# Prompt rows on seven cores, sample rows on one, and three K pairs inside the first conditioning units

## The chip, the cores and the metric

The kernel runs on one Trainium2 chip, as one program on 8 of its cores. Each core has its own inputs and writes its own rows of the outputs; the cores exchange nothing. The time is device microseconds (us) of the slowest core, the median of several executions. The kernel is written by hand in Bass: one instruction stream for each engine, held together by semaphores. In the text PE is TensorE, DVE VectorE, ACT ScalarE, POOL GpSimd and SP SyncE.

## The reference

Two layers, run on 512 prompt rows and, with the same weights, on 32 sample rows that have a past of 512 cached rows. All of it is fp32.

```
h = rmsnorm(x) * (1 + scale) + shift              # shift, scale, gate = silu(c) @ w_ada + b_ada
# layer 0
qa, ka, va, cq, ckv, kpe, gate = split(h @ w_in)  # 1024, 1024, 1024, 512, 512, 64, 2048 wide
A, 8 heads: w = softmax(q1 k1) - lam * softmax(q2 k2);  o_a = w @ va      # q, k halves of 64
B, 8 heads: q_lat = (cq @ w_uq) @ w_uk;  p = softmax(q_lat ckv + rope(cq @ w_uqr) kpe)
            o_b = (p @ ckv) @ w_uv
x = x + gate_ada * ((concat(o_a, o_b) * silu(gate)) @ w_out)
# layer 1
u, gate = split(h1 @ w_in_pool);  d = trailing_mean(u) - u       # windows 2, 4, 8, 16
x = x + gate_ada * (((d @ w_grp) * scale * silu(gate)) @ w_out_pool)
y = rmsnorm(x)
```

A query reads every key whose chunk of 64 frames is not later than its own. The sample's keys are its cache followed by its own 32 rows. Besides y, the new k, v, ckv and kpe rows and the last 15 pool rows are outputs. D is 2048, so KT = 16 tiles of 128 along the contraction.

## The kernel before

**Who does what.** Each core owns 64 prompt rows. It computes them with a halo of 16 rows ahead of them (for the pool windows), and beside them all 32 sample rows: M = 112 rows of its own. Keys and values are needed for all rows, so each core computes K, V and the latent (C) for R = 544 rows: 32 sample and 512 prompt rows. The sample's work is the same on all cores.

**Units.** All weights are read once, as units of 512 KB (128 partitions by 1024 columns, `UNIT`), in the order of the list `UNITS`. SP issues them into 11 slots of SBUF (`SLOTS`, buffer `w_raw`); a slot is loaded again when TensorE has finished the unit in it (`unit_done`). There are 452 units. Most kinds are split: ScalarE rounds a unit to `w_hi` (L1116) and VectorE makes the rest `w_lo` (L1333); a product then is three matmuls for each 128 weights, h_hi by w_hi, h_lo by w_hi and h_hi by w_lo. A split is placed in ScalarE's and VectorE's order up to `LEAD` = 8 units ahead of its use, with `HIGH` = 4 buffers of w_hi, by `plan_ahead`. The conditioning ("ada") units and the sample's caches are not split.

**The order** of all work is one list, `STEPS`, which `build_schedule` writes; each engine walks through it and does its part of each step, in order, waiting where a semaphore says so. Behind a waiting instruction its whole engine stands. In `build_schedule`, `unit(kind, chunk, part)` is one weight unit, `expand(a)` is the turn of one 512-wide piece of the conditioning into columns (`modT` on PE, `mod` on DVE), and `add("h", j=j)` makes four of the 16 tiles of h.

**The stages.**
1. 64 ada units for scale and shift of layer 0: first all scale pieces (`SCALE0`), then all shift pieces (`SHIFT0`). An ada unit is four groups of matmuls of 256 columns with 32 rows each. x (transposed, 4.46 MB) is loaded after the units named in `X_AFTER`. DVE scales x by 1/rms and (1 + scale) (`xscale`, L1393) and later adds the shift and forms `h_hi`, `h_lo` (L1401). The first units of K0 and K1 stand near the end.
2. The projections. K, V, C and P are "wide": for each 128 output features, all 544 rows stream past the weights. 544 columns don't fit one PSUM bank, so each 128 weights are loaded for two matmuls of 272 columns in two banks. Two chunks are in flight. Between them stand q, cq and gate units (rows of the core's own 112, 512 columns a matmul) and 9 chunks of late ada units. V and C are turned into rows by `rowsT` on PE.
3. Attention. 22 softmaxes: 8 "dp" (type A, prompt), 4 "ds" (type A, sample, two heads each, over the cache), 2 "ms" and 8 "mp" (type B, sample and prompt). The cache comes as units of its own (kc, vc, ccT, kpc, ccR). For each one: scores into a pair of banks, the maximum (`most`, L1467), exp on ScalarE (`pd`, `pm`, L1223 and L1227), weights turned on PE, values. Two pairs of banks alternate by `f.nth`, so that a score waits only for the exp of the softmax two before it: `pe.wait_ge(exped, f.nth - 1)`. Between them `fill(i)` puts other units.
4. Output projection, norm 1, pool mixer, output projection and the final norm, all on the core's 112 rows, all split.

## Time and profile before

| | |
|---|---|
| median of 3 executions | 999.37 us (998.97 to 1015.71) |
| profiled execution, own time | 1001.27 us |
| its span, slowest core (core 4) | 999.7 us |
| spans of all cores | 989.8 to 999.7 us |
| mean granted TensorE clock by core | 0.916 to 0.945 |
| TensorE busy, of core 4 | 890.7 us, 89% |
| VectorE, ScalarE busy | 445.7 and 388.8 us |
| DMA | 249.19 MB, mean 249 GB/s |
| first K product starts | 126.3 us |
| first score starts | 519.0 us |

The span is from the first to the last instruction of the core; the own time holds a little more. The granted clock is a share of 2.4 GHz. All cores run the same stream, so one core stands for all. Busy shares are averages over stages with different limits.

### The profile page before, as it was taken

The page shows a single profiled execution, that of the slowest core. Times are in us where ns is not written, and L with a number is a line of the kernel's source. Part 1 is how long each engine was busy: PE and PEld are TensorE (multiplying, and loading weights), DVE is VectorE, ACT ScalarE, POOL GpSimd, SP SyncE. Part 2 cuts the span into 40 slices and gives each one's busy share as a digit, 9 for nine tenths or more (in the row PEclk, how much of TensorE's full clock was granted, in tenths as well). Part 3 has the DMA queues.
Part 4 walks back from the last instruction along what each step waited for, and adds up shares of the span by engine and source line. Part 5 has one row for each costly group of instructions (what it writes and reads, how often), then busy time and mean ns, then how long its engine had stood idle before and what let it go on. Part 6 is the DMA issues. An engine that isn't in the chain of part 4 may idle for free.

```text
span 999.7 us, 16867 instructions; the slowest of 8 cores (989.8 to 999.7 us)
## 1 busy us (share of the span) xinstructions
PE 890.7 (89%) x6046; PEld 680.1 (68%) x6046; DVE 445.7 (45%) x622; ACT 388.8 (39%) x601; POOL 19.6 (2%) x40
## 2 busy tenths in 40 slices
PE   3477699999999999999998999999989949999894
PEld 0122288898898888898884877655668636777662
DVE  0044464242333353343325022133534757888785
ACT  0132254233323543233213132132324746777663
POOL 2000000000000000000010000000000000000000
PEclk9996599999999999999997797889999979999998
DMA  8999995598788677578567585752967967999992
GB/s 247 330 341 322 339 303 169 179 289 266 229 249 271 216 246 279 174 269 283 183 222 242 182 267 199 237 170 79 302 210 226 285 193 232 329 332 334 333 325 87
DMA packets 68484, 249.19 MB, mean 249 GB/s; under 512 B 8519, under 2 KB 8584, under 8 KB 67511
## 3 DMA queue, kind: packets, MB, share of 16 engines
q1 hardware_dynamic: 66756, 242.47, 74.2%
q0 software_dynamic: 1648, 5.65, 2.0%
q8 instruction: 51, 0.84, 0.3%
q14 instruction: 29, 0.24, 0.1%
HBM read 245.74 MB, written 2.34 MB: 248 GB/s over the span
## 4 chain that ended last, share of the span: by engine, by line
PE 75%; DMA 12%; DVE 4%; ACT 3%; issue 3%; SPq 2%; DVEq 0%; ACTq 0%
PE banks L791 72%; DMA w_raw<-in_weights 12%; SPq L724 2%; DVE w_lo L1333 1%; ACT w_hi L1116 1%; PE banks L803 1%; PE banks L875 1%; PE banks L1028 0%; PE banks L896 0%; DVE h_lo L1401 0%; DVE pd L1513 0%; DVE h_t L1566 0%; DVE h_t L1571 0%; ACT L1288 0%; DVE ckv_p L1430 0%
## 5 line engine op out<-in xcount | busy, mean ns | idle before, releaser
L1333 DVE TENSOR_TENSOR w_lo<-w_raw,w_hi 128x1024 fp32r<-128x1024 f32 x233 | 279.1, 1223 | 202.1 <-ACT w_hi L1116 200.7
L1116 ACT ACTIVATE w_hi<-w_raw 128x1024 fp32r<-128x1024 f32 x233 | 240.9, 1055 | 157.0 <-DMA w_raw<-in_weights 81.0
L791 PE MATMUL banks<-w_raw,cond 128*32 128x256 f32 x1536 | 121.4, 452 | 49.3 <-DMA w_raw<-in_weights 49.0
L791 PE MATMUL banks<-h_hi,w_hi 128*128 128x272 f32 (+1 forms) x672 | 141.5, 292 | 1.0 <-DVE w_lo L1333 1.0
L791 PE MATMUL banks<-h_lo,w_hi 128*128 128x272 f32 (+1 forms) x672 | 139.7, 289 | 0.0
L791 PE MATMUL banks<-h_hi,w_lo 128*128 128x272 f32 (+1 forms) x672 | 138.7, 288 | 0.0
L791 PEld LDWEIGHTS banks<-w_raw,cond 128*32 128x32 f32 x1536 | 46.9, 119 | 113.4 <-issue 93.0
L791 PEld LDWEIGHTS banks<-h_hi,w_hi 128*128 128x128 f32 (+1 forms) x672 | 106.7, 188 | 5.4 <-issue 2.8
L791 PE MATMUL banks<-w_hi,h_hi 128*112 128x512 f32 x240 | 99.2, 413 | 12.4 <-DVE h_lo L1579 8.8
L791 PEld LDWEIGHTS banks<-h_lo,w_hi 128*128 128x128 f32 (+1 forms) x672 | 105.6, 187 | 0.0
L791 PEld LDWEIGHTS banks<-h_hi,w_lo 128*128 128x128 f32 (+1 forms) x672 | 105.2, 187 | 0.0
L791 PE MATMUL banks<-w_hi,h_lo 128*112 128x512 f32 x240 | 96.2, 401 | 0.0
L791 PE MATMUL banks<-w_lo,h_hi 128*112 128x512 f32 x240 | 95.7, 399 | 0.0
L791 PEld LDWEIGHTS banks<-w_hi,h_hi 128*112 128x112 f32 x240 | 42.6, 178 | 28.8 <-issue 18.0
L791 PEld LDWEIGHTS banks<-w_hi,h_lo 128*112 128x112 f32 x240 | 42.7, 178 | 14.2
L791 PEld LDWEIGHTS banks<-w_lo,h_hi 128*112 128x112 f32 x240 | 43.0, 179 | 10.8
L1123 ACT ACTIVATE ada_rows<-banks 128x256 f32<-128x256 f32 x24 | 9.0, 374 | 85.1 <-PE banks L791 85.1
L791 PEld LDWEIGHTS banks<-c_sel,ada_rows 128*128 128x128 f32 x192 | 28.3, 225 | 14.7 <-issue 14.5
L1345 DVE TENSOR_TENSOR mod<-banks,c_biasT 128x8 f32<-128x8 f32 x24 | 3.9, 163 | 65.6 <-PE banks L791 65.4
L791 PE MATMUL banks<-ckvT,qlp 128*80 128x512 f32 x64 | 32.6, 657 | 0.0
L791 PE MATMUL banks<-c_sel,ada_rows 128*128 128x2 f32 x192 | 29.9, 278 | 2.9 <-ACT ada_rows L1123 2.9
L791 PE MATMUL banks<-w_hi,y_hi 128*112 128x512 f32 x64 | 25.9, 405 | 5.2 <-DVE w_lo L1333 5.2
(278 smaller groups left out, 935.0 us busy)
## 6 DMA issues: line engine op xcount, KB each, us to landing
w_raw<-in_weights SPq DMA_DIRECT2D x452, 512.0 KB, 8.7
xT<-in_xT SPq DMA_DIRECT2D x4, 1088.0 KB, 23.8
x<-in_x_rows POOLq DMA_DIRECT2D x1, 896.0 KB, 5.8
scale_b<-in_scale_pool POOLq DMA_DIRECT2D x1, 896.0 KB, 6.7
gfin_b<-in_gfin POOLq DMA_DIRECT2D x1, 896.0 KB, 10.6
out_y<-x SPq DMA_DIRECT2D x4, 224.0 KB, 2.6
out_k<-kT POOLq DMA_DIRECT2D x8, 56.0 KB, 4.2
out_v<-v_p POOLq DMA_DIRECT2D x1, 320.0 KB, 3.2
```

What stands on the lines that cost most here:

```text
L724: sp.dma_start(raw[:, s.slot], i["weights"][s.unit]).then_inc(raw_in[s.slot], 16)
L791: return pe.matmul(out, lhsT, rhs, start=start, stop=stop)
L803: m = pe.transpose(PS[0:width, s.lane, q * n_rows:(q + 1) * n_rows], src[:, q * width:(q + 1) * width], c["ident"][0:n_rows, 0:n_rows])
L875: m = pe.transpose(PS[:, 4, j * P:(j + 1) * P], vT[:, BLOCKS[j + 1]], c["ident"][:])
L1116: act.activation(hi[:, w.high], raw[:, w.slot], ACT.Copy).then_inc(w_upper, 1)
L1123: act.activation(ada_rows[:, s.nth % 2, :], PS[:, s.bank, 0:AW], ACT.Copy).then_inc(row_free[s.bank], 1)
L1333: dve.tensor_tensor(lo[:, w.slot], raw[:, w.slot], hi[:, w.high].bitcast(F32), ALU.subtract).then_inc(w_lower, 1)
L1345: ins = dve.tensor_tensor(mod[:, which, ks, :], PS[:, s.bank, 0:8].rearrange("p (k g) -> p k g", g=2), c["biasT"][:, which, ks][:, :, None ...
```

## The change

**Rows.** The cores divide up. Seven of them (`PROMPT_CORES`) own prompt rows, 74 each (`OWN`), with a halo of 15: M = 89. The eighth takes the sample rows alone. All eight still run one and the same stream, on different inputs. Keys and values are computed for R = 512 rows, and 32 more keys (`EXTRA`) come from inputs, so a score has NK = 544 keys on every core. What the sample core's keys hold beyond its own rows (its cache) comes as inputs `given_k`, `given_v`, `given_c`, `given_cT`, `given_p`; on every core these are loaded and added to what is computed, and on the prompt cores they are zeros. They are 6.16 MB on POOL's queue right after h of j = 3, and 0.8 MB with the rope tables ahead of attention. VectorE adds them as it takes the products out of PSUM, K among them, which ScalarE did before.

**Wide products.** 512 rows fit one bank: each 128 weights meet one matmul of 512 columns. A wide chunk is now 256 features wide in two banks ("K pair"), with four units instead of two. The number of matmuls of 512 columns is 1008, as many as there were pairs of 272.

**The first stage.** SCALE0 and SHIFT0 pieces alternate by j. After each pair of them h of that j is made, and then the unit j of three K pairs, K0, K1 and K2 (`WIDE_BANKS`), is multiplied while the next ada units arrive. So 9 units of K stand inside the ada units, and the last three (K0, K1, K2 with j = 3) follow h of j = 3, behind one more chunk of ada units. x is 4.19 MB and is loaded ahead of all weights. The scale step (`xscale`) and the addition of the shift are now both in the step h: 4 scale passes, 4 shift passes and 4 subtractions, each of 128 by 512, for each j.

**Attention.** 16 softmaxes, 8 dp and 8 mp. A type A score fills four banks (two halves of 64 features by two halves of 272 keys), a type B score two. They always are the same banks, so a score waits for the exp of the softmax right before it. Weights are turned and multiplied in 5 blocks of keys (`KB`). The kinds kc, vc, ccT, kpc and ccR are gone. There are 439 units.

**Small things.** The conditioning has one column instead of two (`modT`, `mod`), and the gate rows are spread by `gateb` alone.

```
-HALO = 16
-NQ = HALO + OWN
-M = NS + NQ
-R = NS + NP
-HALF = R // 2
+PROMPT_CORES = CORES - 1
+OWN = -(-NP // PROMPT_CORES)
+HALO = 15
+M = HALO + OWN
+R = 512
+EXTRA = 32
+NK = R + EXTRA
+HALF = NK // 2
...
+    for j in range(4):
         for p in range(8):
-            unit("ada", a, p)
-            if 0 <= 8 * j + p - 12 < KT:
-                add("square", k=8 * j + p - 12)
-            if 8 * j + p == 29:
-                add("rstd")
-            if p == 2 and j:
-                expand(SCALE0[j - 1])
-    early = {(3, 3): ("K", 0), (3, 6): ("K", 1)}
-    for j, a in enumerate(SHIFT0):
+            unit("ada", SCALE0[j], p)
+            if j == 0:
+                add("square", k=2 * p)
+                add("square", k=2 * p + 1)
+            if j and p == 2:
+                expand(SHIFT0[j - 1])
+                add("h", j=j - 1)
+            if j and p == 7:
+                unit("K", 0, j - 1)
+        if j == 0:
+            add("rstd")
         for p in range(8):
-            unit("ada", a, p)
+            unit("ada", SHIFT0[j], p)
             if p == 2:
-                expand(SCALE0[-1] if j == 0 else SHIFT0[j - 1])
-                if j:
-                    add("h", j=j - 1)
-            if p >= 3 and 5 * j + p - 3 < KT:
-                add("xscale", k=5 * j + p - 3)
-            if (j, p) in early:
-                unit(*early[j, p], 0)
+                expand(SCALE0[j])
+            if j and p == 3:
+                unit("K", 1, j - 1)
+            if j and p == 7:
+                unit("K", 2, j - 1)
+    for n_g, go in enumerate(chunks.pop()):
+        go()
+        if n_g == 2:
+            expand(SHIFT0[3])
+            add("h", j=3)
+    for i in range(3):
+        unit("K", i, 3)
...
-                        pool.wait_ge(wide_free, s.wide)
-                        pool.dma_start(o["k"][s.chunk - 1], kT[:, s.chunk - 1, 0:M]).then_inc(out_done, 16)
+                if s.kind == "h" and s.j == 3:
+                    pool.wait_ge(h_ready, KT)
+                    for k in range(K_PAIRS):
+                        pool.dma_start(kT[:, 2 * k:2 * k + 2], i["given_k"][:, 2 * k:2 * k + 2]).then_inc(given_k_in[k], 16)
+                    pool.dma_start(given_c[:], i["given_c"][:, 0:QT]).then_inc(given_c_in, 16)
+                    pool.dma_start(ckv_p[:, QT], i["given_c"][:, QT]).then_inc(given_c_in, 16)
+                    for b in range(KB):
+                        pool.dma_start(v_p[:, b], i["given_v"][:, b]).then_inc(given_v_in, 16)
+                elif s.kind == "K" and s.last:
...
@@ -853,30 +803,28 @@
                         m = mm(dst, a_lo[:, at, 0:M], wh[:, ws], False, k == n_k - 1)
                     m.then_inc(unit_done, 1)
                 elif s.kind in WIDE_KINDS:
-                    b = 2 * (s.wide % 2)
-                    if s.first and s.wide >= 2:
-                        pe.wait_ge(wide_free, s.wide - 1)
+                    if s.first:
+                        if 3 <= s.wide < 5:
+                            pe.wait_ge(k_free, s.wide - 2)
+                        elif s.wide == 5:
+                            pe.wait_ge(k_free, K_PAIRS)
+                        elif s.wide > 5:
+                            pe.wait_ge(wide_free, s.wide - 5)
                     n_k = KT // PARTS[s.kind]
-                    width = UNIT // n_k
+                    width = DQK if s.kind == "P" else P
                     for kk in range(n_k):
                         k = n_k * s.part + kk
-                        if s.wide <= 1:
+                        if s.wide == 0:
                             pe.wait_ge(h_ready, k + 1)
-                        ws = slice(kk * width, (kk + 1) * width)
-                        for n, (w, h) in enumerate(((wh, h_hi), (wh, h_lo), (wl, h_hi))):
-                            for a in range(2):
-                                m = mm(PS[0:width, b + a, 0:HALF], w[:, ws], h[:, k, a * HALF:(a + 1) * HALF],
-                                       k == 0 and n == 0, k == KT - 1 and n == 2)
+                        for e in range(UNIT // (n_k * width)):
+                            at = kk * (UNIT // n_k) + e * width
+                            for n, (w, h) in enumerate(((wh, h_hi), (wh, h_lo), (wl, h_hi))):
+                                m = mm(PS[0:width, s.bank + e, :], w[:, at:at + width], h[:, k, :], k == 0 and n == 0, k == KT - 1 and n == 2)
...
@@ -953,120 +892,62 @@
                     m.then_inc(unit_done, 1)
                 elif s.kind == "scores":
                     f = s.soft
-                    if f.nth >= 2:
-                        pe.wait_ge(exped, f.nth - 1)
-                    if f.nth < 2:
-                        pe.wait_ge(wide_free, n_wide)
...
+                elif s.kind == "h":
+                    ks = range(4 * s.j, 4 * s.j + 4)
+                    for k in ks:
+                        dve.scalar_tensor_tensor(out=xT[:, k], in0=xT[:, k], scalar=aff[:, 0, k:k + 1], in1=rstd[:],
+                                                 op0=ALU.mult, op1=ALU.mult).then_inc(x_scaled, 1)
+                    for k in ks:
+                        dve.wait_ge(x_scaled, k + 1)
+                        dve.scalar_tensor_tensor(out=xT[:, k], in0=row_mask[:], scalar=mod[:, 0, k:k + 1], in1=xT[:, k],
+                                                 op0=ALU.mult, op1=ALU.add).then_inc(x_shifted, 1)
+                    for k in ks:
+                        dve.wait_ge(x_shifted, k + 1)
+                        dve.wait_ge(h_upper, k + 1)
+                        dve.tensor_tensor(h_lo[:, k], xT[:, k], h_hi[:, k].bitcast(F32), ALU.subtract).then_inc(h_ready, 1)
+                elif s.kind == "K" and s.last:
+                    dve.wait_ge(given_k_in[s.chunk], 16)
                     for e in range(2):
```

(The line that adds the given keys follows in the step of K, as one addition for each bank.)

VectorE, around the first h step, before. `mod` is the conditioning in columns, `xT` x transposed, `h_lo` the low part of h; scaling passes of x stand ahead of it, and the first split comes at row 69:

```order
36 L1393 SCALAR_TENSOR_TENSOR xT<-xT,aff,rstd 128x512
37 L1393 SCALAR_TENSOR_TENSOR xT<-xT,aff,rstd 128x32
38 L1393 SCALAR_TENSOR_TENSOR xT<-xT,aff,rstd 128x512
39 L1345 TENSOR_TENSOR mod<-banks,c_biasT 128x8 [waits lane_done7]
40 L1351 MEMSET lam_w 1x1 [waits lane_free7]
41 L1401 SCALAR_TENSOR_TENSOR h_lo<-xT,mod,h_hi 128x32 [waits h_upper,x_scaled]
42 L1401 SCALAR_TENSOR_TENSOR h_lo<-xT,mod,h_hi 128x512
43 L1401 SCALAR_TENSOR_TENSOR h_lo<-xT,mod,h_hi 128x32 [waits h_upper,x_scaled]
44 L1401 SCALAR_TENSOR_TENSOR h_lo<-xT,mod,h_hi 128x512
45 L1401 SCALAR_TENSOR_TENSOR h_lo<-xT,mod,h_hi 128x32 [waits h_upper,x_scaled]
46 L1401 SCALAR_TENSOR_TENSOR h_lo<-xT,mod,h_hi 128x512
47 L1401 SCALAR_TENSOR_TENSOR h_lo<-xT,mod,h_hi 128x32 [waits h_upper,x_scaled]
```

VectorE, around the first h step, in the changed kernel:

```order
17 L1183 TENSOR_TENSOR mod<-banks,c_biasT 128x4 [waits dve_step,lane_done7,early_in]
18 L1186 SCALAR_TENSOR_TENSOR aff<-mod,c_gnorm 128x4 [waits lane_free7]
19 L1170 TENSOR_TENSOR w_lo<-w_raw,w_hi 128x1024 [waits dve_step,w_upper]
20 L1183 TENSOR_TENSOR mod<-banks,c_biasT 128x4 [waits lane_done7]
21 L1221 SCALAR_TENSOR_TENSOR xT<-xT,aff,rstd 128x512 [waits lane_free7]
22 L1221 SCALAR_TENSOR_TENSOR xT<-xT,aff,rstd 128x512 x3
23 L1225 SCALAR_TENSOR_TENSOR xT<-row_mask,mod,xT 128x512 [waits x_scaled] x4
24 L1230 TENSOR_TENSOR h_lo<-xT,h_hi 128x512 [waits x_shifted,h_upper] x4
25 L1170 TENSOR_TENSOR w_lo<-w_raw,w_hi 128x1024 [waits w_upper] x2
```

Here the split of the first K unit (`w_lo`) stands ahead of `mod` and of the scaling passes, and the scaling passes stand between `mod` and the first `h_lo`, where before there were none left.

TensorE, at the first two scores, before. `kT`, `qT` are keys and queries, `maskk`, `maskq` add the mask; then follow uqr units and the turns of ckv:

```order
1770 L791 MATMUL banks<-kT,qT 80x512 [waits wide_free,lane_free7]
1771 L791 MATMUL banks<-maskk,maskq 80x512
1772 L791 MATMUL banks<-kT,qT 80x512
1773 L791 MATMUL banks<-maskk,maskq 80x512
1774 L791 MATMUL banks<-kT,qT 80x512 [waits wide_free,lane_free7]
1775 L791 MATMUL banks<-maskk,maskq 80x512
1776 L791 MATMUL banks<-kT,qT 80x512
1777 L791 MATMUL banks<-maskk,maskq 80x512
1778 L791 MATMUL banks<-w_raw,cqT 112x512 [waits raw_in2,row_free5,lane_free7]
1779 L791 MATMUL banks<-w_raw,cqT 112x512
1780 L791 MATMUL banks<-w_raw,cqT 112x512 [waits raw_in3]
1781 L791 MATMUL banks<-w_raw,cqT 112x512
```

TensorE, at the first two scores, in the changed kernel:

```order
1688 L740 MATMUL banks<-kT,qT 89x272 [waits k_free,wide_free,lane_free4,lane_free7]
1689 L740 MATMUL banks<-maskk,maskq 89x272
1690 L740 MATMUL banks<-kT,qT 89x272
1691 L740 MATMUL banks<-maskk,maskq 89x272
1692 L740 MATMUL banks<-kT,qT 89x272
1693 L740 MATMUL banks<-maskk,maskq 89x272
1694 L740 MATMUL banks<-kT,qT 89x272
1695 L740 MATMUL banks<-maskk,maskq 89x272
1696 L740 MATMUL banks<-kT,qT 89x272 [waits exped]
1697 L740 MATMUL banks<-maskk,maskq 89x272
1698 L740 MATMUL banks<-kT,qT 89x272
1699 L740 MATMUL banks<-maskk,maskq 89x272
```

Each score has eight matmuls of 272 columns in place of four of 512, and the second score now waits for `exped`, with all of TensorE's later work behind it.

## Rows read from the trace of the kernel before

**Rows 1.** the chain that ended last, by engine (page part 4)
```profile
PE 75%; DMA 12%; DVE 4%; ACT 3%; issue 3%; SPq 2%; DVEq 0%; ACTq 0%
```

**Rows 2.** busy time by stretch: us, PE, PEld, DVE, ACT, POOL, granted clock, DMA, GB/s
```profile
0.00:126.30 126.30, 74.01 (x541) 27.28 (x541) 38.82 (x89) 25.46 (x47) 7.05 (x17) 0.84 0.97 316
126.30:519.00 392.70, 387.34 (x3124) 349.10 (x3121) 145.67 (x177) 136.91 (x203) 3.77 (x7) 0.99 0.73 239
519.00:765.00 246.00, 227.97 (x1523) 161.45 (x1524) 86.36 (x172) 73.66 (x169) 5.66 (x10) 0.89 0.64 209
530.00:555.00 25.00, 19.90 (x93) 12.68 (x94) 9.66 (x22) 8.40 (x24) 0.54 (x1) 0.68 0.54 194
765.00:999.70 234.70, 201.35 (x865) 142.26 (x863) 174.82 (x187) 152.76 (x182) 3.12 (x6) 0.95 0.85 272
```

**Rows 3.** timeline of TensorE: start, length, form; pairs of 272, then 512
```profile
402.57 0.42 PE L791 MATMUL banks<-h_lo,w_hi 128*128 128x272 f32 x2
...
408.07 0.41 PE L791 MATMUL banks<-h_hi,w_lo 128*128 128x272 f32 x2
408.32 0.40 PE L791 MATMUL banks<-w_hi,h_hi 128*112 128x512 f32 x1
...
410.86 0.39 PE L791 MATMUL banks<-w_hi,h_lo 128*112 128x512 f32 x1
```

**Rows 4.** timeline of TensorE, modT rows in the ada units
```profile
68.75 0.59 PE L791 MATMUL banks<-c_sel,ada_rows 128*128 128x2 f32 x2
...
95.14 0.37 PE L791 MATMUL banks<-c_sel,ada_rows 128*128 128x2 f32 x1
...
107.75 0.37 PE L791 MATMUL banks<-c_sel,ada_rows 128*128 128x2 f32 x1
```

**Rows 5.** timeline of ScalarE at the first split
```profile
122.03 1.06 ACT L1116 ACTIVATE w_hi<-w_raw 128x1024 fp32r<-128x1024 f32 x1 [8.40 <-DMA w_raw<-in_weights]
```

**Rows 6.** groups of VectorE by form: count, busy us, mean ns, idle before
```profile
L1333 DVE TENSOR_TENSOR w_lo<-w_raw,w_hi 128x1024 fp32r<-128x1024 f32 x233 | 279.1, 1223 | 202.1 <-ACT w_hi L1116 200.7 <-DVE pg L1589 0.5 <-DVE mod L1345 0.2
...
L1393 DVE SCALAR_TENSOR_TENSOR xT<-xT,aff,rstd 128x512 f32<-128x512 f32 x16 | 12.0, 747 | 0.0
...
L1467 DVE TENSOR_REDUCE st<-banks 80x2 f32<-80x1024 f32 x8 | 9.8, 1221 | 23.6 <-PE banks L791 23.6
```

**Rows 7.** timeline of TensorE: first K product; eight late ada units
```profile
126.28 0.60 PE L791 MATMUL banks<-h_hi,w_hi 128*128 128x272 f32 x1
...
129.17 0.31 PE L791 MATMUL banks<-h_hi,w_hi 128*128 128x272 f32 x1
...
525.32 3.66 PE L791 MATMUL banks<-w_raw,cond 128*32 128x256 f32 x64
```

**Rows 8.** timeline of TensorE: the sample's softmaxes, and one type B score
```profile
604.27 0.48 PE L791 MATMUL banks<-comb_s,ps 128*128 128x64 f32 x3
...
609.77 0.49 PE L1028 MATMUL banks<-c_ident,pd 80*128 80x80 f32 x4
612.75 0.60 PE L791 MATMUL banks<-ckvT,qls 128*128 128x32 f32 x2 [2.49 <-issue]
...
627.65 0.63 PE L791 MATMUL banks<-w_raw,cond 128*32 128x256 f32 x7
...
668.00 0.72 PE L791 MATMUL banks<-pts,w_raw 128*128 128x128 f32 x5
...
679.91 1.02 PE L791 MATMUL banks<-stage,ones 128*128 128x448 f32 x2
681.05 1.02 PE L791 MATMUL banks<-ckvT,qlp 128*80 128x512 f32 x2
...
685.56 0.44 PE L1028 MATMUL banks<-c_ident,pm 80*128 80x80 f32 x4
```

**Rows 9.** timeline of ScalarE: one type A softmax
```profile
602.63 0.67 ACT L1223 ACTIVATE pd<-banks,st 80x512 f32<-80x512 f32 x1
...
603.86 0.20 ACT L1223 ACTIVATION_READ_ACCUMULATOR pd<-banks,st 80x1 f32 x1
```

More of the change, by code:

```diff
@@ L110, in __init__ @@
     def __init__(self):
-        self.unit, self.split, self.row, self.ada, self.stage, self.scored = 0, 0, 0, 0, 0, 0
-        self.wide, self.done, self.turns, self.by_row, self.projecting, self.attention = 0, 0, 0, 0, False, False
+        self.unit, self.split, self.row, self.ada, self.stage = 0, 0, 0, 0, 0
+        self.wide, self.done, self.turns, self.by_row, self.projecting, self.attention = 0, 0, 0, 0, True, False
         self.lane = {4: 0, 7: 0}
@@ L160, in unit @@
             s.wide = wide_of[kind, chunk]
+            s.bank = WIDE_BANKS[s.wide] if s.wide < 3 else 2 * (s.wide % 2 == 0)
         if kind in ROW_KINDS:
-            if part == 0 or kind == "ccR":
+            if part == 0:
                 row_of[kind, chunk] = next_row(kind)
@@ L684, in program @@
                 row_last[s.kind, s.chunk] = s
+        wide_last = [s for s in UNITS if s.kind in WIDE_KINDS and s.last]
+        first_mp = [f for f in PLAN.soft if f.what == "mp"][0]
         def rows_out(kind, chunk):
@@ L832, in _ @@
                         at = 4 * s.chunk + k if s.kind == "grp" else k
-                        if s.kind in ("q", "cq", "gate"):
-                            pe.wait_ge(h_ready, k + 1)
-                        elif s.kind == "out" and kk == 0:
+                        if s.kind == "out" and kk == 0:
                             if s.first:
-                                f = [f for f in PLAN.soft if s.bank in (f.pair, f.pair + 1 if f.what == "ms" else f.pair)][-1]
+                                f = [f for f in PLAN.soft if s.bank < f.banks][-1]
                                 pe.wait_ge(exped, f.nth + 1)
@@ L1117, in _ @@
                     split_next += 1
-                if s.unit is not None and s.last and s.kind not in ("kc", "ccT", "kpc", "out", "pout", "uqr", "uv", "grp"):
+                if s.unit is not None and s.last and s.kind not in ("K", "out", "pout", "uqr", "uv", "grp"):
                     act.wait_ge(unit_done, s.done)
@@ L1624, in tables @@
     pool = np.zeros((M + STATE, 4, M), np.float32)
     for g, w in enumerate(WIN):
-        for s in range(NS):
-            for back in range(w):
-                pool[s - back if s >= back else M + STATE + s - back, g, s] += np.float32(1.0) / np.float32(w)
-            pool[s, g, s] -= 1.0
         for q in range(OWN):
-            at, p = NS + HALO + q, OWN * core + q
+            at, p = HALO + q, (OWN * core if prompt else PAST) + q
+            if not prompt and q >= NS:
+                continue
```

922 lines of the change are left out of this document (366 added, 556 removed).

## The prediction

> **What bounds the kernel now.** I read the chain of waits first. It is TensorE's own work for three quarters, and DMA, the landing of weight units, for an eighth [rows 1]. Then come the stretches [rows 2], which show where each of the two holds. Up to 126.3 us, where the first K product starts, the DMA engines are 0.97 busy and TensorE 74 of 126 us: weights set the pace. From there to 519.0, where the scores start, TensorE is busy 387.3 of 392.7 us at a granted clock of 0.99 with the DMA engines at 0.73: the number and the length of matmuls set the pace. From 519 to 765 (attention) TensorE is busy 228.0 of 246.0 at 0.89, and nothing else is near its limit. After 765 (norm 1, pool mixer, output) DMA and TensorE alternate. The change touches the first three stretches, each with a limit of its own, so each gets a sum of its own. All sums are against the profiled execution: span 999.7, own time 1001.3, hence 1.6 us outside the span, and 1.9 us above the median of 999.37.
>
> **The prices.** A product over 544 rows is two matmuls of 272 columns. From 402.57 to 408.07 are 22 such pairs, 0.250 us a pair; from 408.32 to 410.86 are 11 matmuls of 512 columns, 0.231 us each [rows 3], of which I take 0.230. A core's wide products stay 1008 in number, so 512 columns alone give 1008 x (0.250 - 0.230) = 20.2 us.
>
> The Trainium skill ("TensorE: Matmul & The Clock Gate", on the gap between back-to-back issues) states N / 2.4 GHz plus about 2.5 ns for warm matmuls: 2 x 115.8 against 215.7 ns. By that estimate the saving is 1008 x 15.9 ns = 16.0 us, four less than the rows give; the rows' pairs are slower than the rule by 18 ns, and the measured pitch decides. By the rule the forecast would be 961.
>
> **Stretch 1, the ada units and three K pairs.** Units of 512 KB arrive at a pace that two modT rows show: 95.14 (right after unit 42) to 107.75 (after unit 50), 12.61 us for 8 units, 1.576 us each [rows 4]. The first K unit is unit 24 of the changed order. In the trace the modT after unit 26 is at 68.75 [rows 4]; two units less, and 0.3 MB less of x, puts its landing at 64.6. Then ScalarE's w_hi 1.06 and VectorE's w_lo 1.22 [rows 5, 6] with 0.3 of hand-over, as this split now stands ahead of the modulation in both engines' order, then mod, then the h step: its first k is ready after 4 scale, 4 shift and 1 subtract passes of 0.747 [rows 6], 6.7 us. K0.0 starts at 74.5. The products eat k at 24 x 0.230 = 5.5 us a unit, four k; VectorE gives a k each 0.75, so they don't wait again.
>
> One period (four ada units' worth of h): 16 ada units at 3.66 / 8 = 0.46 [rows 7] less what is hidden, 7.3; two modT with turns, 1.8; three K units 16.5, plus 1.4 for the first, which starts at the lower clock (126.28 to 129.17 is 2.9 us before the pitch drops [rows 7], six pairs at 0.455); and the wait for h, 6.7 less the five ada units that lie beside it, 4.4. Sum 31.4, against 19 units x 1.576 = 29.9 of DMA. Both are close, so neither hides the other wholly: I take 32. Three periods and 2.5 for the three splits that now stand ahead of the last h (the row at 122.03 shows a w_hi that holds what is behind it for 8.4 us until its unit lands [rows 5]) give **173** for the start of K0.3, where before it was 126.3 with none of these 216 matmuls done.
>
> **Stretch 2, to the scores.** 392.7 before. Out of it: 1008 pairs x 0.250 = 252.0, in again 792 x 0.230 = 182.2, so -69.8; one ada chunk moves ahead, -4.5. Nothing else of weight changes: q, cq and gate products stay 512 columns, 336 of them, only with 89 instead of 112 rows of output, and their price follows the columns. That leaves 318.4; scores start at **491** instead of 519.0. The caches' loads (6.16 MB, on POOL's queue) cost 18.5 us of DMA at 332.7 GB/s; with 152 units x 1.576 = 240 that is 258 of 318: hidden, if they land by the evacuation of their K pair. Their addition rides on VectorE's evacuation, and VectorE is 146 of 393 us busy [rows 2]. So nothing.
>
> **Stretch 3, attention.** Removed: the sample's share. One sample softmax of type A is 604.27 to 609.77, 5.5 us, four times 22; type B 612.75 to 627.65, 14.9 for both; ccR 668.00 to 679.91, 11.9 [rows 8]. Sum -49. Added: 544 keys in place of 512. A type B score takes 681.05 to 685.56, 4.5 us [rows 8]; a sixteenth more and a second mask matmul are 0.5, eight times 4, and the thinner type A scores 2. A fifth block of keys beside four in transposes and values is a quarter more of work that multiplies the same keys by fewer columns than the scores, about 1 us for each type B softmax: 8. Sum +14, an estimate. Removed waits of the sample part (2.49 idle at 612.75): -6 in all. Added wait: scores(n) now wait until softmax n-1 is exponentiated, not n-2. Behind it in TensorE's order stand all the later projections, so this is not free. VectorE's reduction of the scores takes 1.22 us [rows 6], ScalarE's two exponentials 602.63 to 604.06, 1.43 us [rows 9], with two hand-overs 3.0; the matmuls between two scores cover part, except where two scores stand in a row (first and second). 8 of type A at 2.0, two thirds of it uncovered, and 8 of type B at 1.5 (one exponential less): 28. Bounds: nothing (all covered) and 8 x 3.0 + 8 x 2.3 = 42. Sum 246 - 49 + 14 - 6 + 28 = **233**, which keeps the loss to the clock of the stretch as it is.
>
> **Stretch 4.** 234.7 before; 0.46 MB less of constants, -1.5: 233.2.
>
> 491 + 233 + 233 = 957 span; + 1.6 outside, - 1.9 profile against median: **957 us**.
>
> **The rivals.**
> (a) Attention keeps its density. If the other work in between covers the scores' wait and the clock goes up to that of stretch 2 for want of the sample's thin matmuls, stretch 3 is 200: 924. For: units are planned eight ahead, and most steps between two scores are long; against: the row at 530 to 555, where TensorE was busy 19.9 of 25 us, and the clock 0.68 [rows 2], is of the same sort of work.
> (b) Stretch 1 follows the DMA alone: K0.3 at 64.6 + 3 x 29.9 + 8 = 163, so 947. For: the ada units in the trace lie at 0.97 DMA [rows 2]. Against: eleven slots are 11 x 1.576 = 17 us of cover, and a slot frees only when its unit is multiplied, so products bunched at 5.5 us a unit stall the stream.
> (c) The given loads and the weights share the DMA engines right where K units are needed fastest (K evacuation waits for them): the whole 18.5 us comes on top, 976. For: stretch 1 has no spare DMA; against: the loads start only after h 3, at about 165, where TensorE runs past the stream. The Trainium skill ("DMA: Bandwidth & Descriptors", on queues, rings and completion order) says that an engine takes turns between its queues; by that the loads would get half the rate while they last, and be through in twice 18.5 = 37 us, with weights at half pace so long; the K units need 5.5 us each against 3.2, so even then they would not starve. No run shows it yet.
> (d) Slower in stretch 1: a K unit runs at the lower clock all through, as TensorE waits for weights between (0.455 a pair of 272 [rows 7], hence 0.428 for 512, 10.3 a unit). The 17.9 us of three units become 31 and the period 45, or 51 if the stream stalls behind them as well; K0.3 at 212 to 230, the kernel at 996 to 1014, of which I take 1013. It turns the change into a loss at a period over 46. For: TensorE is 74 of 126 us busy there, and the first products in the trace do start so. Against: 2.9 us of work was enough to raise it.
> (e) Slower in attention: single-filled banks make the stretch thin, and the clock follows. With the whole stretch at the 0.68 of [rows 2], its 205 us of work at 0.89 become 268 plus 18 idle, 286: 1010. It decides at a stretch over 276, which is a clock below 0.71.
> (f) The change doesn't do what it says (the K units land so late that they finish after the ada units): as (d), a part of its chance.
>
> **Chances.** Forecast 957 (940 to 975) 0.50; (a) 0.17; (b) 0.09; (c) 0.13; (d) with (f) 0.05; (e) 0.06. Range: from just below (a) to (c) with the upper bound of the waits on top (976 + 14), **922 to 992**, which leaves out (d), (e) and a part of (a) that falls lower. A difference under 2% (about 20 us, what a measurement tells from none) would be 979 to 1019: (d) and (e) in part, (c) with the upper bound. Faster 0.82, same 0.14, slower 0.04.
>
> **What would show it.** K0.0's first matmul near 74 and K0.3's near 173; a pitch of 0.230 in the wide products; TensorE's idle time in stretch 1 put down to h_lo after modT, five ada units deep; first score near 491; waits on exp of about 2 us each at 16 scores, which the list of TensorE's waits would name as ScalarE pd and pm; granted clock in stretch 1 above 0.84 and in attention about 0.89. I am wrong if K units in stretch 1 take over 7 us each, or if attention's idle time is over 45 us, or if the last core is the sample's, whose work differs only in data.

## The result and the profile after

The changed kernel is slower. Over four runs its median is 1057.64 us (1017.98 to 1098.76) against 999.7 before; two of the four were disturbed, and the two that weren't, 1021.39 and 1017.98, give a ratio to before of 1.0202, with a 95% interval of 1.016 to 1.0245. The profiled execution took 1021.39, its slowest core (core 6) has a span of 1019.7 us, the others 999.7 to 1017.1, at granted clocks of 0.897 to 0.914. The sample's core (core 7) has 1007.3, in the midst of the others. The forecast was 957, in a range of 922 to 992.

The chain that ended last, by engine, answers to [rows 1]:

```profile
PE 65%; DMA 13%; ACT 6%; issue 6%; DVE 5%; SPq 1%; DVEq 0%; ACTq 0%
```

ScalarE and "issue" doubled, TensorE lost ten points. The stretches of core 6 (us, then busy PE, PEld, DVE, ACT, POOL, the granted clock, DMA share, GB/s) answer to [rows 2]. They are cut at the start of K0.0, of K0.3 (the first K unit behind the last h), of the first score, and at the end of the last uv unit:

```profile
0.00:76.40 76.40, 26.40 (x210) 8.93 (x210) 24.67 (x45) 18.84 (x30) 6.48 (x16) 0.87 0.95 288
76.40:185.90 109.50, 85.26 (x648) 60.66 (x648) 37.83 (x57) 20.99 (x31) 0.00 (x0) 0.87 0.82 284
185.90:515.70 329.80, 312.36 (x1781) 232.94 (x1781) 129.58 (x144) 110.55 (x152) 10.08 (x19) 0.97 0.83 264
515.70:770.60 254.90, 202.30 (x1400) 150.49 (x1401) 74.56 (x139) 63.62 (x126) 4.69 (x8) 0.84 0.51 173
770.60:1019.70 249.10, 193.12 (x883) 131.59 (x881) 172.70 (x179) 148.59 (x174) 3.09 (x6) 0.90 0.77 254
```

| | before | forecast | measured, core 6 | off by |
|---|---|---|---|---|
| K0.3 starts | - | 173 | 185.9 | +12.9 |
| from there to the first score | - | 318.4 | 329.8 | +11.4 |
| attention | 246.0 | 233 | 254.9 | +21.9 |
| the rest | 234.7 | 233.2 | 249.1 | +15.9 |
| span | 999.7 | 957.6 | 1019.7 | +62.1 |

So the miss has four places. Each has its lines in the trace.

**The end.** VectorE's last four passes and SP's issue of the y stores, in the timeline (start, length, what):

```profile
987.53 2.74 DVE L1376 SCALAR_TENSOR_TENSOR x<-x,ss,gfin_b 89x512 f32<-89x512 f32 x4 [0.17 <-DVE ss L1369]
988.36 15.42 SPq L672 DMA_DIRECT2D out_y<-x  x4
```

and the last 14.7 us of the span as a stretch:

```profile
1005.00:1019.70 14.70, 0.00 (x0) 0.00 (x0) 0.00 (x0) 0.00 (x0) 0.00 (x0) 0.50 0.06 24
```

From 990.3, where the last pass ends, to 1019.7 are 29.4 us in which no engine computes. In their second half the DMA engines are 0.06 busy, the share of one of 16, at 24 GB/s. 712 KB of y are being stored. Before, the same two lines on core 4 were:

```profile
993.75 2.74 DVE L1556 SCALAR_TENSOR_TENSOR x<-x,ss,gfin_b 112x512 f32<-112x512 f32 x4 [0.17 <-DVE ss L1549]
994.57 2.30 SPq L727 DMA_DIRECT2D out_y<-x  x4
```

The last pass ended at 996.5 and the span at 999.7: 3.2 us for 896 KB.

**Attention.** TensorE's waits from 515 to 760 us (in total, times, longest):

```profile
PE banks L740 <- ACT pm L1086: 20.7, 7, 6.6
PE banks L740 <- ACT pd L1082: 16.4, 7, 4.7
```

Together 37.1 us where the forecast had 28 of 0 to 42. One of the short ones, ScalarE first, then TensorE:

```profile
634.59 0.54 ACT L1096 ACTIVATE pt<-banks 128x445 f32<-128x445 f32 x1 [0.20 <-PE banks L752]
635.03 0.70 ACT L1086 ACTIVATE pm<-banks,st 89x544 f32<-89x544 f32 x1
```

```profile
635.97 2.04 PE L740 MATMUL banks<-ckvT,qlp 128*89 128x272 f32 x8 [1.53 <-ACT pm L1086]
```

The exp (`pm`) that the score at 635.97 waits for runs right behind the copy of the turned weights (`pt`) of an older softmax. TensorE's turn of these weights is the last thing before the score. The maximum was there at 634.1, so here the exp could have run 1 us sooner. In three waits, of 6.6, 4.7 and 6.0 us, it is far more. This is the one of 4.7, VectorE, then ScalarE, then TensorE:

```profile
669.42 0.72 DVE L1300 TENSOR_REDUCE st<-banks 89x1 f32<-89x544 f32 x1 [10.98 <-PE banks L740]
670.25 0.15 DVE L1301 TENSOR_SCALAR st<-st 89x1 f32<-89x1 f32 x1
```

```profile
676.91 0.54 ACT L1096 ACTIVATE pt<-banks 128x445 f32<-128x445 f32 x1 [15.71 <-PE banks L752]
677.47 1.28 ACT L1108 ACT_TABLE_LOAD   x1
678.76 0.50 ACT L1108 ACTIVATE pd<-pd 128x356 f32<-128x356 f32 x1
679.28 1.28 ACT L1086 ACT_TABLE_LOAD   x1
680.58 0.71 ACT L1086 ACTIVATE pm<-banks,st 89x544 f32<-89x544 f32 x1
```

```profile
681.52 3.45 PE L740 MATMUL banks<-ckvT,qlp 128*89 128x272 f32 x8 [4.71 <-ACT pm L1086]
```

The maximum is there at 670.4, and ScalarE stands idle. But `pt` is ahead in its order and waits until TensorE turns the weights at 676.2; behind it come a step of the norm of the type A outputs (`pd<-pd`) and two table loads, and only then the exp, ten us after it could have run. These three waits are 17.3 of the 37.1 us. And the stretch's granted clock is 0.84, not 0.89.

**The ada units.** The K units behind each h, on TensorE (idle time and releaser in brackets):

```profile
76.47 0.76 PE L740 MATMUL banks<-h_hi,w_hi 128*128 128x512 f32 x1 [9.43 <-DVE h_lo L1230]
111.53 0.76 PE L740 MATMUL banks<-h_hi,w_hi 128*128 128x512 f32 x1 [6.72 <-DVE h_lo L1230]
146.83 0.77 PE L740 MATMUL banks<-h_hi,w_hi 128*128 128x512 f32 x1 [7.36 <-DVE h_lo L1230]
185.93 0.77 PE L740 MATMUL banks<-h_hi,w_hi 128*128 128x512 f32 x1 [10.12 <-DVE h_lo L1230]
```

The periods are 35.1, 35.3 and 39.1 us. (Medians of the eight cores: K0.0 starts at 74.3, K0.3 at 184.3.) VectorE ahead of the first h:

```profile
68.92 1.23 DVE L1170 TENSOR_TENSOR w_lo<-w_raw,w_hi 128x1024 fp32r<-128x1024 f32 x1 [13.79 <-ACT w_hi L996]
70.06 0.15 DVE L1183 TENSOR_TENSOR mod<-banks,c_biasT 128x4 f32<-128x4 f32 x1
70.33 2.74 DVE L1221 SCALAR_TENSOR_TENSOR xT<-xT,aff,rstd 128x512 f32<-128x512 f32 x4
```

It stood idle 13.8 us for the K unit's w_hi, with `mod` and all of h queued behind that split.

**The projections.** TensorE's waits, before from 126.4 to 519:

```profile
PE banks L791 <- DVE w_lo L1333: 4.3, 4, 2.4
```

and after, behind K0.3's start, from 186 to 515.7:

```profile
PE banks L740 <- DVE w_lo L1170: 5.7, 5, 2.5
PE banks L752 <- DVE lam_w L1253: 5.1, 1, 5.1
PE banks L752 <- ACT lam_w L1011: 4.0, 3, 1.6
```

(Two more, of 1.2 and 1.1 us, are for `v_p`, and the 10.1 us at 185.9 belong to the ada units.) The `lam_w` lines are waits of the turns of q, cq and gate rows for rows that have just been computed; before, there were none. The longest, and the same turn (of cq) before, with what stands ahead of it on TensorE:

```profile
323.35 0.39 PE L740 MATMUL banks<-w_hi,h_lo 128*89 128x512 f32 x1
328.86 0.83 PE L752 MATMUL banks<-c_ident,stage 89*128 89x89 f32 x4 [5.12 <-DVE lam_w L1253]
```

```profile
279.16 0.41 PE L791 MATMUL banks<-h_hi,w_lo 128*128 128x272 f32 x2
279.41 0.55 PE L803 MATMUL banks<-c_ident,stage 112*128 112x112 f32 x4
```

Before, a wide unit of 6 us (`h_hi,w_lo`) stood between the last light unit of a chunk (`w_hi,h_lo`) and its turn, in all seven chunks. Now four of the seven turns follow their last light unit directly, and these are the four that wait. The pitch is as forecast. From 196.09 to 199.95 are 17 matmuls of the wide products, 0.227 us each, against 0.250 for a pair [rows 3]:

```profile
196.09 0.39 PE L740 MATMUL banks<-h_lo,w_hi 128*128 128x512 f32 x1
...
199.95 0.39 PE L740 MATMUL banks<-h_hi,w_hi 128*128 128x512 f32 x1
```

### The profile page after: what moved, and what is told of

Read it like the earlier page. It is cut to its first block, busy times and chain, and to the rows that moved or that the text cites. A ratio compares the mean times of both kernels' runs of the same rounds, so it can differ in the third digit from the quotient of the medians.

```text
span 1019.7 us, 14117 instructions; the slowest of 8 cores (999.7 to 1019.7 us)
## 1 busy us (share of the span) xinstructions
PE 819.4 (80%) x4918; PEld 584.6 (57%) x4918; DVE 439.3 (43%) x560; ACT 362.6 (36%) x510; POOL 24.3 (2%) x49
## 4 chain that ended last, share of the span: by engine, by line
PE 65%; DMA 13%; ACT 6%; issue 6%; DVE 5%; SPq 1%; DVEq 0%; ACTq 0%
PE banks L740 63%; DMA w_raw<-in_weights 13%; ACT w_hi L996 2%; PE banks L752 2%; DVE w_lo L1170 1%; ACT pd L1082 1%; SPq L669 1%; ACT pm L1086 1%; DVE pd L1333 0%; DVE xT L1221 0%; DVE h_lo L1230 0%; DVE xT L1225 0%; DVE st L1297 0%; ACT L1125 0%; ACT L1086 0%
## 5 line engine op out<-in xcount | busy, mean ns | idle before, releaser
L740 PE MATMUL banks<-h_hi,w_hi 128*128 128x512 f32 (+1 forms) x336 | 137.6, 410 | 39.6 <-DVE h_lo L1230 33.6
L740 PE MATMUL banks<-h_lo,w_hi 128*128 128x512 f32 (+1 forms) x336 | 135.1, 402 | 0.0
L740 PE MATMUL banks<-h_hi,w_lo 128*128 128x512 f32 (+1 forms) x336 | 134.5, 400 | 0.0
L740 PE MATMUL banks<-w_hi,h_hi 128*89 128x512 f32 x240 | 98.2, 409 | 8.9 <-DVE h_lo L1393 8.6
L740 PEld LDWEIGHTS banks<-h_hi,w_hi 128*128 128x128 f32 (+1 forms) x336 | 65.0, 194 | 60.1 <-issue 45.2
L740 PE MATMUL banks<-w_hi,h_lo 128*89 128x512 f32 x240 | 96.2, 401 | 0.0
L740 PE MATMUL banks<-w_lo,h_hi 128*89 128x512 f32 x240 | 95.9, 400 | 0.0
L740 PEld LDWEIGHTS banks<-h_hi,w_lo 128*128 128x128 f32 (+1 forms) x336 | 64.7, 193 | 15.4
L740 PEld LDWEIGHTS banks<-h_lo,w_hi 128*128 128x128 f32 (+1 forms) x336 | 65.1, 194 | 14.3
L740 PE MATMUL banks<-ckvT,qlp 128*89 128x272 f32 x128 | 40.7, 472 | 24.1 <-ACT pm L1086 20.7
L740 PEld LDWEIGHTS banks<-w_lo,h_hi 128*89 128x89 f32 x240 | 38.1, 159 | 16.4 <-issue 0.6
L740 PEld LDWEIGHTS banks<-c_sel,ada_rows 128*128 128x128 f32 x192 | 24.1, 197 | 10.2 <-issue 10.1
L740 PE MATMUL banks<-kT,qT 64*89 64x272 f32 x64 | 13.9, 520 | 17.6 <-ACT pd L1082 16.4
```

The source lines that it names most:

```text
L740: return pe.matmul(out, lhsT, rhs, start=start, stop=stop)
```

## The experiments

The theory after reading: three places of order and shape, none of them part of the idea, took more than the idea gave: the y stores of 89 rows go through one DMA engine; exp stands last in its iteration now that a score waits for the exp right before it; the splits of K units stand ahead of h. The rivals: these are effects of something common (single banks, the arrival of units, the given loads), and undoing them moves the loss elsewhere.

**e1_y80**, the changed kernel with the y stores cut (`cols` stands for the 512 columns of each j):

```
-                sp.dma_start(o["y"][:, cols], x[:, cols])
+                for r in (slice(0, 80), slice(80, M)):
+                    sp.dma_start(o["y"][r, cols], x[r, cols])
```

> The changed kernel, with each of the four y stores issued as two, 80 rows and 9 rows. In the trace of the changed kernel 29.4 us pass between the last pass of VectorE and the end, at a DMA share of 0.06, which is one engine of 16; before it was about 3 us with 112 rows. Theory S (a store of 89 rows, a number that 16 doesn't divide, goes through one DMA engine): the tail falls to 3 to 7 us (the 9 rows still go through one), the kernel is 22 to 27 us shorter than the changed one, about 994. Rival (the tail is the wait for HBM or for the other cores' stores): the tail stays above 20 us and the time within 5 us of the changed kernel.

Measured: 0.9936 of the kernel before (0.9891 to 0.9982), against 1.0202 for the changed kernel, so about 26 us gained. The end of its slowest core, whose span is 996.3 us:

```profile
990.28 2.73 DVE L1377 SCALAR_TENSOR_TENSOR x<-x,ss,gfin_b 89x512 f32<-89x512 f32 x4 [0.17 <-DVE ss L1370]
991.11 3.25 SPq L673 DMA_DIRECT2D out_y<-x  x8
```

The tail is 3.3 us instead of 29.4, and from the last uv unit to the end the cores take 225.1 us instead of 248.8 (medians). Theory S holds, the rival is out.

**e6_before89**, the reverse: the kernel before with its 112 rows stored as 89 and 23.

> The kernel before, with each of its four y stores of 112 rows issued as two, of 89 and of 23 rows; nothing else. Theory S (a row count that 16 doesn't divide goes through one DMA engine): 112 rows x 2 KB x 4 through one engine at 25 GB/s are some 36 us, less if the two stores use different engines, so 25 to 36 us longer than before. Rival (89 rows are slow for another reason of the changed kernel): no change.

Measured: 1.0484 (1.0437 to 1.053), slower by 48 us, more than expected. On its slowest core, with a span of 1047.7, the last pass ends at 1011.2:

```profile
1025.00:1047.00 22.00, 0.00 (x0) 0.00 (x0) 0.00 (x0) 0.00 (x0) 0.00 (x0) 0.50 0.07 26
```

That is a tail of 36.5 us at the share of one engine: the 33 us more than before's 3.2 that theory S gives. It is there on every core: from the last uv unit to the end all eight take 263.1 to 265.1 us, against 230.3 to 234.7 before. The other 15 lie ahead of the tail. From the first K product to the first score cores 2, 3, 6 and 7 take 409 to 410 us, at a granted clock of 0.92 in the midst of it, and the other four 392 to 394, as before. The edit touches nothing there, and I can't explain it; on core 0 the whole span is 1020.7.

**e13_pool**, e10_turns (below) with whole stores of 89 rows, from POOL's queue:

> e10_turns (936.8, 0.9377 of the kernel before), with the four y stores whole again, 89 rows each, but issued from POOL's queue instead of SP's. In the trace of the changed kernel the store of 89 ckv rows from POOL landed in 3.6 us while the y stores of 89 rows from SP took 29. Theory Q (it is the pair of 89 rows and SP's queue that puts a store on one engine; POOL's queue spreads 89 rows over the engines): the tail after VectorE's last pass is 4 to 8 us, the time within 4 us of e10. Rival (89 rows alone do it, and the ckv store was quick because its rows differ): the tail is 25 us or more, the time about 958.

```profile
out_y<-x POOLq DMA_DIRECT2D x4, 178.0 KB, 2.8
```

Each store landed in 2.8 us, and the tail on the slowest core is 941.4 - 933.7 = 7.7 us (e10: 3.7, with 80 and 9 rows on SP's queue). Theory Q holds: of the two queues, 89 rows are slow on SP's only. The kernel is at 0.9419 (0.9389 to 0.9449), 4 us behind e10.

**e2_exp**, exp to the front of its iteration, and the turn of the weights ahead of it with it, banks unchanged (one hunk, joined):

```
         if 1 <= i < len(sm) + 1:
             add("norm", soft=sm[i - 1])
+        if 2 <= i < len(sm) + 2:
+            turned(sm[i - 2])
+        if i < len(sm):
+            add("exp", soft=sm[i])
         fill(i)
         if i >= 3:
             values(sm[i - 3])
         fill(i)
-        if 2 <= i < len(sm) + 2:
-            turned(sm[i - 2])
         fill(i)
         if i > len(sm):
             take(output, 2)
-        if i < len(sm):
-            add("exp", soft=sm[i])
```

> The changed kernel, with the exp of softmax i (and the turning of weights ahead of it) moved from the end of its iteration to its beginning, right behind the maximum; the banks stay single. Theory E (the 37 us that TensorE waits for pd and pm come from exp standing last in ScalarE's order of the iteration, so that it ends only after the next score wants to start): these waits fall below 10 us, the attention stretch from 255 to about 225, the kernel by 25 to 35, about 990. Rival (one set of banks by itself costs the wait, wherever exp stands): the waits stay above 25 us and the time falls by less than 10.

Measured: 0.977 (0.9735 to 0.9804), 43 us less than the changed kernel, beyond the expectation. TensorE's waits in attention:

```profile
PE banks L740 <- ACT pd L1082: 6.2, 2, 4.7
```

with 2.2 more for pm, so 8.4 instead of 37.1; most of what is left, 4.7, is the second score of all, which follows the first directly. Attention takes 205.8 us, median of the cores, against 250.0. Only 28.7 of these 44 are the waits. In e4_all, which has the same order, TensorE is busy 183.3 us in this stretch instead of 202.3 for the same matmuls, and the granted clock is 0.93 instead of 0.84:

```profile
509.60:717.90 208.30, 183.30 (x1401) 138.30 (x1401) 74.44 (x139) 64.39 (x126) 4.68 (x8) 0.93 0.62 211
```

Theory E holds, and single banks alone don't cost the wait.

**e3_lead5**, splits of the first stretch nearer to their use:

```
-        ... SPLITS[splits].unit <= s.last_unit + LEAD:
+        ... SPLITS[splits].unit <= s.last_unit + (5 if s.last_unit < 84 else LEAD):
```

> The changed kernel, with splits placed at most 5 units ahead instead of 8 up to unit 84, so that no split of a K unit stands ahead of the modulation and h in ScalarE's and VectorE's order. Theory L (VectorE had 13.8 us of idle time ahead of the w_lo at 68.9 and made mod only behind it, so h came about 8 us late in each period): the first K product starts near 71 instead of 76.5, the period falls from 35.1 to about 31, K of j=3 starts near 168 instead of 186, and the kernel is 12 to 20 us shorter, about 1003. Rival (the stretch is bound by the arrival of units, and the late h is hidden behind it): less than 5 us shorter.

Measured: 1.0118 (1.0067 to 1.0169), 8 us less than the changed kernel: between theory and rival. The K units in it:

```profile
69.85 0.76 PE L740 MATMUL banks<-h_hi,w_hi 128*128 128x512 f32 x1 [3.86 <-DVE w_lo L1170]
105.25 0.77 PE L740 MATMUL banks<-h_hi,w_hi 128*128 128x512 f32 x1 [7.28 <-DVE w_lo L1170]
141.67 0.76 PE L740 MATMUL banks<-h_hi,w_hi 128*128 128x512 f32 x1 [7.28 <-DVE w_lo L1170]
177.01 0.76 PE L740 MATMUL banks<-h_hi,w_hi 128*128 128x512 f32 x1 [7.28 <-DVE w_lo L1170]
```

The first product comes 6.6 us sooner (4.8 in the medians of the cores), as theory L says, and K0.3 at 177.3 instead of 184.3 (medians). But the periods stay at 35 to 36: the split now stands behind h, and TensorE waits for w_lo instead. The order was the cause of the late start and of the late K0.3 (an extra 3 to 5 us), not of the period.

**e4_all**, the three together:

> The three edits together (stores of 80 and 9 rows, exp at the beginning of its iteration, splits at most 5 ahead in the first stretch). If the three causes are separate and on the path, the gains add: 24 + 30 + 16 = 70 less than the changed kernel, about 950, close to what was forecast. Rival (something common, the clock or the rate of weights, takes back what each gives): 970 or more.

Measured: 945.16 us, 0.9415 (0.9396 to 0.9433). The product of the three single ratios to the changed kernel, times its 1.0202, is 0.944: they add. The causes are separate, and the theory holds against the rival of something common.

**e5_scale**, e4 with h's scale passes as soon as the scale is known (a step of its own behind `expand(SCALE0[j])`), and **e7_spread**, with K0 and K1 one ada unit later on top:

> e4_all (945.2, 0.9415 of the kernel before), with the four scale passes of h taken out of the step h and put right behind the modT of the scale piece, as soon as it is known. Stretch 1 in e4 has periods of 35.8, 36.9 and 35.5 us, with a wait of 7.3 for w_lo behind h in each. Theory P (TensorE's own row of work plus this wait is the period): 2.7 us of VectorE leave the wait, so it falls to 4.6, four times, K of j=3 starts near 168 instead of 178, kernel 8 to 11 shorter, about 936. Rival (the arrival of units bounds the period, 19 x 1.576 = 29.9 plus what slots can't hide): waits go over to units, less than 3 us shorter.

> e5_scale, with the K0 unit one ada unit later and K1 one later (K0 after unit 0 and K1 after unit 4 of the shift piece instead of after unit 7 of scale and 3 of shift). Theory P: one more ada unit lies beside h, 0.5 to 1.6 us less wait in each period, 2 to 5 us shorter than e5. Rival (slots): no difference within 2 us.

Measured: 0.9408 (0.9388 to 0.9427) and 0.9395 (0.9374 to 0.9416), neither apart from e4 nor from one another. In the trace theory P is right about its stretch: the wait in a period is 4.68 in e5, the period 34, and K0.3 starts at 170.5 instead of 176.9, medians of the cores. On its slowest core:

```profile
173.54 0.77 PE L742 MATMUL banks<-h_hi,w_hi 128*128 128x512 f32 x1 [4.68 <-DVE w_lo L1172]
```

In e7 the wait stays at 4.7 and K0.3 starts at 171.1, so the later K units gained nothing there. And the first score of e5 starts only 2.3 us sooner, at 504.1 instead of 506.4. The projections behind it take 333.9 instead of 329.6: most of the gain is given back there. Why, I didn't settle.

**e8_nogiven**, e4 with `pool.memset(..., 0.0)` in place of the given K, V and C loads, so it leaves out the cache in the sample core's attention; the additions stay:

> e4_all without the given K, V and C rows: POOL writes zeros in their place (so the sample core's attention lacks its cache), 6.16 MB of loads are gone, all additions stay. In stretch 2 of the changed kernel ScalarE waited 9.7 us for a unit near 304 to 314, and TensorE lost 12.8 us more to waits than before. Theory G (the given loads take the DMA engines from the weights): these waits go, stretch 2 is 8 to 13 us shorter than the 331 of e4, the kernel about 935. Rival (the waits are the order of VectorE and ScalarE around wider evacuations): less than 3 us.

Measured: 0.946 (0.9386 to 0.9534), no gain. Without 6.16 MB the projections take 329.1, with them 329.6 (medians of all cores). Two cores of e8 took 343 there, at a granted clock of 0.89; the other six, at 0.98, have a median of 326.3. So the loads cost at most some 3 us, not 8 to 13, and theory G falls.

**e9_klate**, e4 with all K units behind the last h:

```
-            if j and p == 7:
-                unit("K", 0, j - 1)      # and K1, K2 likewise
...
     for i in range(3):
-        unit("K", i, 3)
+        for p in range(4):
+            unit("K", i, p)
```

> e4_all with none of the K units inside the ada units: all 12 units of the three K pairs come behind the last h. It gives the worth of the k-outer products. TensorE's work of 9 units, 9 x 5.5 = 50 us, moves out of the ada units, which then follow the arrival of 72 units and x, 12.6 + 72 x 1.576 + about 8 = 134, so K starts near 142 instead of 178 with 50 us more to do. Theory K (K inside the ada units gains little, since each period is longer than the arrival of its units): 7 to 15 us longer than e4, about 957. Rival (it hides all three units of each period, 50 us less the 4 periods' waits): 30 us or more longer.

Measured: 0.9585 (0.9567 to 0.9603), 17 us more than e4. K starts at 145.97 on the slowest core, 4 us behind what the arrival of units had given (142), and the first score at 524.0 instead of 506.4 (medians). So the K products inside the ada units are worth 17 us of the 50 us of products that they put inside the ada units, nearer to theory K than to its rival.

**e11_turns4** and **e10_turns**, e4 and e7 with the turns of q, cq and gate rows two light units later:

```
         light += chunk_units(kind, j)
+        if held:
+            light.insert(len(light) - 6, held.pop())
+        held.append(turn_later(kind, j))
+    light += held
```

> e4_all, with the turns of q, cq and gate rows two light units later in TensorE's order instead of right behind the last unit of their chunk. In e4, TensorE waits 9.1 us in stretch 2 at these turns (5.1 at cq, 1.0 to 1.6 at three others), none of which was there before. Theory T (the turn stands right behind its product and waits for ScalarE's or VectorE's evacuation): stretch 2 is 7 to 10 us shorter and so is the kernel, about 937. Rival (the wait moves to another place, as the splits are late then): less than 3 us.

> e7_spread (0.9395 of the kernel before) with the same later turns. If stretch 1 and stretch 2 gains add, 0.931 of the kernel before, about 935; if something downstream takes them back, 0.938 or more.

Measured: 937.34 us, 0.9364 (0.9332 to 0.9396), and 936.75 us, 0.9377 (0.9322 to 0.9432). The projections take 325.2 us in e11 against 329.6 in e4; part of the wait stayed and only changed its name, since the next product of cq rows waits in its place. On the slowest core of e11, from 185 to 508:

```profile
PE banks L745 <- DVE stage L1256: 4.9, 1, 4.9
```

About 5 us are gained, less than the 7 to 10 of theory T. e11 is 6.4% faster than the kernel before; e10 can't be told from it. In e10 the later turns bring the projections from 333.7 to 326.6 and the first score to 495.6, 6.6 us ahead of e11's, and the median of the cores' spans is 925.2 against 929.7. But the slowest core, which is the time, ends at 935.2 against 933.9. So e10 came out near the 0.938 of its rival; why the slowest core gains nothing stays open.

## Why the prediction was wrong, by its own steps

**Prices: held.** 512 columns cost 0.227 to 0.230 us against 0.250 for a pair of 272. The rows of the changed kernel agree with the rows that the sum was made of, and not with the 0.216 of the Trainium skill's rule ("TensorE: Matmul & The Clock Gate", on the gap between back-to-back issues), to which the prediction had preferred them.

**Stretch 1: mechanism held, sizes off, +12.9.** K0.0 came at 76.5 for 74.5 (median of the cores 74.3). The failed term is "the wait for h, 6.7 less the five ada units that lie beside it, 4.4": it was 6.7, 7.4 and 10.1. I had seen that the split stands ahead of h and charged it once, 0.3 of hand-over for the first and 2.5 for the last three; but it stands there in every period, and the periods were 35.1 to 39.1 against 32. e3 removed this and won 8 us. With the split behind h the period still is over 35, since then w_lo is late by as much. K units never ran at the lower clock for long (rival d): the matmuls right behind each wait follow one another at 0.43 us for 2.8 to 5 us, then at 0.23. K0.3 stayed far ahead of the 212 to 230 of that rival.

**Stretch 2: the sum of matmuls held, +11.4 came from waits that "Nothing else of weight changes" left out.** TensorE was busy 312.4 us, where 387.3 - 69.8 - 4.5 is 313.0. The 9.1 us at the turns are new, for the wide units no longer stand ahead of them. On the median of the cores the stretch is 326.8, 8 over. Moving the turns gave 4 to 5. That the given loads are hidden was right to some 3 us, as e8 shows, so the 18.5 us of rival (c) fall; whether queues take turns no run here shows.

**Stretch 3: the failed step is "the matmuls between two scores cover part", and that the sum "keeps the loss to the clock of the stretch as it is".** I priced the wait at 28 us by the time that max and exp take, and asked whether TensorE has work between two scores. It has. But ScalarE's order has exp behind the copy that TensorE's last work of the iteration releases, so that work covers little of it: 37.1 us. The waits weren't spread as I had them either. Type A has 16.4 us, as forecast (16). Type B has 20.7 for 12, and 17.3 of these are the three waits in which the norm of the outputs or the turn stands ahead of exp. Before, exp stood in the same place, and two pairs of banks hid it: that trace has no wait on it. With the thinner stretch the clock went from 0.89 to 0.84 and the same 1400 matmuls took 202.3 us in place of the 183.3 that they take in e4. My sum had both the waits (28) and the old loss to the clock, and no link between them. Rival (e) named that link and put its price much too high; its 205 us of work also hold the 18 of idle time that it adds once more. TensorE's idle time in the stretch was 52.6 us, over the 45 that I had named as a sign of being wrong. The sum without any wait, 233 - 28 = 205, is near what e2 and e4 show, 205.8, but partly by luck: 8.4 us of waits are left in them, and their clock is 0.93, not the 0.89 of the sum.

**Stretch 4: the failed step is "0.46 MB less of constants, -1.5", the only term, which left the y stores at their old price.** I looked at how many bytes the rows of 89 move and never at how they are spread. 29.4 us of tail against 3.2 are 26 of the 62 us of the miss. The Trainium skill ("DMA: Bandwidth & Descriptors", "Why a DMA increments its semaphore by 16 and not by 1") states it: a copy issued by a hardware queue uses the largest number of engines, up to 16, that divides the sizes of its slowest dimension, one engine for 127 partitions, while some copies that POOL's queue issues are spread over all 16 even so. 112 is 7 x 16; 89 is prime. By that rule 89 rows are one engine and 80 rows 16. The trace agrees: a DMA share of 0.06 with 89 rows, and a tail of 3.3 us once 80 of them are stored together. The quick stores of e13 agree with the other. With the old tail of 3.2 the rest would have taken 222.9 us on core 6, 10 less than forecast; e4 shows nearly the same (225.3, its short tail included). Three of the ten come from the choice of core 4, at 234.7, where the median of before is 231.7; where the others come from stays open.

**In sum.** 945 us in e4, with the three places of order and shape mended, lies in the case range of 940 to 975. But that is luck in part, for errors of both signs cancel (medians of the cores): K0.3 starts 4 us late and the projections take 11 more, while attention takes 27 less and the rest 8 less than forecast. Its attention, 205.8 at a clock of 0.93, is nearer to the 200 of rival (a) than to 233. And it was not the kernel I had to predict: the 26 us of rows per store and the 44 us of exp's place had their evidence in the diff (M = 89) and in the order of steps, not in the trace of before, where both were hidden.

## What to carry to other kernels

When a change takes away a second buffer, look where the releasing step stands in its engine's order: an exp at the end of an iteration was free with two sets of banks and cost 44 us with one, and moving two steps of the order gave it back with one set. When a tile's row count changes, ask of every transfer from SP's queue whether 16 still divides it, as it does 112 and 80 and not 89, above all of the last one, which nothing hides. And a wait can cost more than its length where the clock is below full: here 28.7 us of waits went together with 19 us of slower matmuls.

## What the runs showed of the hardware that I had not expected

- A store of 89 rows of 2 KB from SP's queue ran at 24 to 26 GB/s with a DMA share of 0.06 to 0.07 (712 KB in 29.4 us); as 80 and 9 rows the same bytes took 3.3 us; from POOL's queue, whole, 2.8 us for each of four.
- TensorE granted 0.84 with 37 us of waits on exp in 255 us, and 0.93 with 8 us in 208, for the same 1400 matmuls.
- 6.16 MB of loads on a second queue beside the stream of weights cost at most some 3 us of a stretch of 330 us in which the DMA engines were 0.85 busy with them and 0.80 without.
- Four matmul turns right behind the product whose rows they turn waited 1.2 to 5.1 us each; behind 5 to 6 us of other matmuls none of the other ten waited, in the two kernels compared.
